# A diffusion layer on eight cores: halo mask folded into scale and shift in the tail, output weighed ahead, and ones multiplied by ones in three gaps of TensorE

## The chip, the cores and the metric

The program runs on the eight cores of one Trainium2 chip at once. Each core has TensorE (PE, matrix products; its weight loads are shown apart as PEld), VectorE (DVE), ScalarE (ACT), GpSimd (POOL) and SyncE (SP, which here only starts transfers). The engines run their own instruction streams and wait for one another by semaphores. No core waits for another: each computes a slice of the output by itself, repeating what it needs. The metric is device time in microseconds of the slowest core.

## The reference

One layer over 2048 latent tokens (a 32 x 64 grid) and 128 context tokens of 1024 channels: a normed input projection, a recurrent and a long-convolution branch, then what matters here, the tail:

```
x   = x + gate1 * (concat(rms_norm(o_r), rms_norm(o_h)) @ w_out)
xn2 = rms_norm(x, g_norm2) * (1 + scale2) + shift2
a, g = split(xn2 @ w_up, 2)          # 2 x 2816 channels
g   = 3x3 depthwise conv on the grid (latent), 3-tap conv (context)
x   = x + gate2 * ((gelu(g) * a) @ w_down)
y   = rms_norm(x, g_final)
```

Latent and context tokens have their own scale, shift and gate vectors. The convolution needs the neighbours of a core's tokens; at the two ends of the sequence they count as zero.

## The kernel before

A core owns 256 latent tokens (four grid rows) and 16 context tokens, 272 columns; with one grid row on either side and one context token on either side its window has 402 columns. Activations lie with channels on the partitions, in eight tiles (KM = 8) of 128 channels. Every matrix value is split into a high and a low part (`ah`/`al` of the activations, `w_hi`/`w_lo` of the weights), and a product is three matmuls: high by high, high by low, low by high.

The order of each engine's work is written out by hand in the function `tail`; nothing is scheduled. Its stages, in time:

- **Output projection** (L1915 to L1917): for each of eight output tiles m PE multiplies 24 tiles of weights; beside the first one it sums the squares of both branches by a matmul with `ones` (`add_squares`, L1857). VectorE makes `rstd` from the sums (`mean` L2091, ScalarE's square root L1956, `inverse` L2097), and then adds the scaled products to the residual `x` (L2121, L2124). ScalarE squares the new `x` (L1977) and splits the next weights, GpSimd makes their low part (L2039).
- **Second norm, scale and shift** (ScalarE L1980 to L1987, GpSimd L2041 to L2055, VectorE L2177 to L2181): for each tile k VectorE multiplies `x` by `rstd` into `mixed` (L2179, semaphore `scaled`). ScalarE scales and shifts the owned columns into `square` (two instructions, L1983, semaphore `shifted`). GpSimd scales and shifts the halo columns (three instructions, L2046), waits for itself (`halo_scaled`), and multiplies each of four halo pieces by 0 or 1, the `edge` mask (L2054, semaphore `halo_shifted`). ScalarE then copies the whole tile into `ah` (`high`, L1959) and VectorE subtracts to `al` (`low`, L2102, semaphore `in_ready`).
- **First products** (`first_products`, L1903): as each tile k becomes ready, PE runs nine matmuls on it, for the first gate piece, the first factor piece and the second gate piece.
- **FFN** (22 pieces f of gate and factor, then 16 half pieces of the down projection, all at L1871): PE works almost without a gap. VectorE convolves and subtracts the low parts, ScalarE evicts, applies Gelu and splits. In the down loop VectorE adds the product to `x` (L2107), ScalarE squares it (L2024), and GpSimd multiplies the odd tiles by the final gain (L2073).
- **Output**: after the last sum of squares, mean, root and reciprocal. VectorE then multiplies the even tiles by gain and `rstd` in one instruction per piece (L2206, eight of them), GpSimd the odd ones by `rstd` (L2080, four), and SP stores the tiles in pairs (L1848) as both of a pair are ready.

## Time and profile before

| what | value |
|---|---|
| median of the runs | 1424.84 us (lowest 1416.98) |
| time of the profiled execution | 1431.97 us |
| span of its slowest core (core 2), which the page shows | 1430.2 us |
| spans of the other cores | 1382.5 to 1415.8 us |
| busy on core 2 | PE 1256.8, DVE 893.1, ACT 712.6, POOL 421.3 us |
| the tail's first matmul to its last, core 2 | 1106.3 to 1420.2 us |

Times in the rows are microseconds from the start of the core's span, unless marked ns. A row of the timeline or of the chain of waits begins with start and duration; x4 at its end means four instructions merged. The granted clock (PEclk) is 1.00 for 2.4 GHz and 0.50 for 1.2 GHz.

### The profile page before, as it was taken

The page shows a single profiled execution, that of the slowest core. Times are in us where ns is not written, and L with a number is a line of the kernel's source. Part 1 is how long each engine was busy: PE and PEld are TensorE (multiplying, and loading weights), DVE is VectorE, ACT ScalarE, POOL GpSimd, SP SyncE. Part 2 cuts the span into 40 slices and gives each one's busy share as a digit, 9 for nine tenths or more (in the row PEclk, how much of TensorE's full clock was granted, in tenths as well). Part 3 has the DMA queues.
Part 4 walks back from the last instruction along what each step waited for, and adds up shares of the span by engine and source line. Part 5 has one row for each costly group of instructions (what it writes and reads, how often), then busy time and mean ns, then how long its engine had stood idle before and what let it go on. Part 6 is the DMA issues. An engine that isn't in the chain of part 4 may idle for free. (4 is left out here: it accounts for less than half of the span.)

```text
span 1430.2 us, 20925 instructions; the slowest of 8 cores (1382.5 to 1430.2 us)
## 1 busy us (share of the span) xinstructions
PE 1256.8 (88%) x7908; PEld 1063.3 (74%) x7908; DVE 893.1 (62%) x1433; ACT 712.6 (50%) x1271; POOL 421.3 (29%) x386
## 2 busy tenths in 40 slices
PE   5588999999999974889979997999967958999996
PEld 1376777777777762678868786887857847999986
DVE  5678468568568671545545654555633866999843
ACT  4563551551452622556747674766745335555531
POOL 4254322322322530031203202120313475232211
PEclk9589999999999987989999999999988989999998
DMA  8630021011111098765575857685653322444460
GB/s 268 186 134 30 27 59 67 35 51 67 48 57 47 1 229 232 232 186 168 165 233 174 233 145 223 190 233 163 201 153 121 124 73 75 152 143 147 152 202 32
DMA packets 125460, 195.17 MB, mean 136 GB/s; under 512 B 16622, under 2 KB 87662, under 8 KB 121710
## 3 DMA queue, kind: packets, MB, share of 16 engines
q1 hardware_dynamic: 116720, 158.63, 37.0%
q10 hardware_dynamic: 8640, 35.20, 8.1%
q8 instruction: 64, 1.05, 0.3%
q14 instruction: 36, 0.29, 0.1%
HBM read 146.63 MB, written 46.96 MB: 135 GB/s over the span
## 5 line engine op out<-in xcount | busy, mean ns | idle before, releaser
L1605 POOL TENSOR_TENSOR early<-early,home 128x512 f32<-128x512 f32 x64 | 85.1, 1335 | 316.2 <-ACT early L1553 316.0
L1871 PE MATMUL tail_banks<-tail_in_hi,tail_w_split 128*128 128x272 f32 (+1 forms) x656 | 148.8, 317 | 0.9 <-POOL tail_w_split L2039 0.9
L1054 PE MATMUL in_banks<-xh_rest,in_w_hi 128*128 128x512 f32 (+2 forms) x384 | 138.1, 360 | 0.0
L1054 PE MATMUL in_banks<-xl_rest,in_w_hi 128*128 128x512 f32 (+2 forms) x384 | 135.2, 352 | 0.0
L1054 PE MATMUL in_banks<-xh_rest,in_w_lo 128*128 128x512 f32 (+2 forms) x384 | 135.2, 352 | 0.0
L480 ACT ACTIVATE padded<-in_banks 128x384 f32<-128x384 f32 (+1 forms) x78 | 33.1, 468 | 163.4 <-PE in_banks L1054 73.9
L1871 PEld LDWEIGHTS tail_banks<-tail_in_hi,tail_w_split 128*128 128x128 f32 x656 | 112.6, 189 | 1.1 <-issue 1.1
L1871 PE MATMUL tail_banks<-tail_in_lo,tail_w_split 128*128 128x272 f32 (+1 forms) x328 | 103.9, 317 | 0.0
L1410 PE MATMUL conv_bank<-hy_spectrum,early 128*128 128x128 f32 x512 | 73.0, 295 | 25.6 <-DMA hy_spectrum<-swap_first_dram 23.0
L2136 DVE SCALAR_TENSOR_TENSOR ffn_hidden<-grid,tail_early,ffn_hidden 128x256 f32<-128x256 f32 x176 | 87.3, 496 | 7.7 <-ACT grid L2001 2.2
L1672 DVE COPY home<-filter_bank 64x512 f32<-64x512 f32 x64 | 44.5, 695 | 74.2 <-ACT home L1565 46.4
L1456 PE MATMUL filter_bank<-f_spectrum,early 128*128 128x128 f32 x512 | 68.7, 286 | 25.1 <-issue 20.7
L1444 PEld LDWEIGHTS filter_bank<-early 128*128 128x128 f32 x512 | 65.1, 198 | 33.0 <-issue 25.8
L1410 PEld LDWEIGHTS conv_bank<-hy_spectrum,early 128*128 128x128 f32 x512 | 66.7, 207 | 29.2 <-issue 25.4
L1456 PEld LDWEIGHTS filter_bank<-f_spectrum,early 128*128 128x128 f32 x512 | 63.9, 200 | 30.5 <-issue 28.1
L1665 DVE TENSOR_TENSOR hy_by_channel<-filter_bank,early 128x512 f32<-128x512 f32 x64 | 44.1, 691 | 67.1 <-PE filter_bank L1444 61.8
L1054 PE MATMUL in_banks<-xh_first,in_w_hi 128*128 128x512 f32 x160 | 71.1, 444 | 10.1 <-ACT y_own L488 5.6
L1444 PE MATMUL filter_bank<-early 128*128 128x128 f32 x512 | 69.6, 284 | 11.0 <-PEq L359 10.5
L1054 PEld LDWEIGHTS in_banks<-xl_rest,in_w_hi 128*128 128x128 f32 x384 | 72.3, 188 | 8.7
L1054 PEld LDWEIGHTS in_banks<-xh_rest,in_w_lo 128*128 128x128 f32 x384 | 72.2, 188 | 8.7
L1054 PEld LDWEIGHTS in_banks<-xh_rest,in_w_hi 128*128 128x128 f32 x384 | 72.2, 188 | 8.6
L140 POOL TENSOR_TENSOR in_w_hi<-in_w_whole,zero 128x1024 fp32r<-128x1024 f32 x20 | 43.6, 2180 | 113.3 <-PE in_banks L1054 83.1
(264 smaller groups left out, 3260.0 us busy)
## 6 DMA issues: line engine op xcount, KB each, us to landing
swap_f_first_dram<-hy_sent SPq DMA_DIRECT2D x64, 256.0 KB, 5.0
f_spectrum<-swap_f_first_dram SPq DMA_DIRECT2D x64, 256.0 KB, 4.8
swap_first_dram<-hy_sent SPq DMA_DIRECT2D x64, 256.0 KB, 4.2
hy_spectrum<-swap_first_dram SPq DMA_DIRECT2D x64, 256.0 KB, 4.8
tail_early<-w_up_in SPq DMA_DIRECT2D x29, 512.0 KB, 3.4
in_w_whole<-w_in_in SPq DMA_DIRECT2D x20, 512.0 KB, 4.1
home<-x_rows_in SPq DMA_DIRECT2D x17, 512.0 KB, 6.2
pre_dram<-in_result SPq DMA_DIRECT2D x8, 1088.0 KB, 6.0
```

The costliest lines, as they stand in the source:

```text
L140: nc.gpsimd.tensor_tensor(wb["hi"][:, u], wb["whole"][:], wb["zero"], ALU.add).then_inc(wb["hi_ready"], 1)
L480: last = nc.scalar.activation(padded[:, to:to + width], bank[:, first:first + width], ACT.Copy)
L1054: last = pe.matmul(by_tile(out, b), weight[:, u, k], in_block(first, rest, b, k), start=(k == 0 and j == 0), stop=(k == KM - 1 and j == 2))
L1410: last = pe.matmul(four(bank)[:, q], second_t[:, g], spectrum[:, g], start=True, stop=True)
L1444: last = pe.matmul(four(bank)[:, q], hidden[:, rt * P:rt * P + P], w3[:, f_order(order, turn)], start=True, stop=True)
L1456: last = pe.matmul(four(bank)[:, q], second_t[:, 4 * j + q], f_spectrum[:, 4 * j + q], start=True, stop=True)
L1605: nc.gpsimd.tensor_tensor(swapped[:, j % 2], swapped[:, j % 2], f_im[:, 4 * j:4 * j + 4], ALU.mult).then_inc(cross_ready, 1)
L1665: nc.vector.tensor_tensor(flat4(taps[:, j % 2]), filtered, flat4(decay[:, 4 * j:4 * j + 4]), ALU.mult).then_inc(out[stage], 1)
L1672: nc.vector.tensor_copy(to[64:128], filtered[64:128])
L1871: last = pe.matmul(out, weight[:, slot, i], value(k), start=(first and i == 0 and j == 0), stop=(final and i == tiles - 1 and j == 2))
L2136: last = nc.vector.scalar_tensor_tensor(out=lat, in0=grid[:, f % 2, dy:dy + OWN_LAT // GRID_W, dx:dx + GRID_W], scalar=tap_weight(f, dy, d ...
```

## The change

Six edits, all in `tail`:

- Four new VectorE instructions after the two branch norms make `edge_scale` and `edge_shift`: scale and shift already multiplied by the mask of either side. GpSimd then makes the halo of a tile in two instructions (scale and shift in one) in place of seven; the two context halo columns go to VectorE, two instructions of one column each.
- ScalarE's loop over tiles runs its copy into `ah` one tile behind its scale and shift; VectorE's subtraction runs two tiles behind its multiplication.
- `keep_busy(count)` lets PE multiply the constant `ones` by itself into a PSUM bank that is later started anew; nothing reads these products. It stands at the head of the tail (8), ahead of the last sum of squares of the second norm (10) and behind it (20).
- All eight tiles of the output are now weighed with the final gain in the down loop (x by gain into `x_weighed`), five by VectorE (0, 2, 4, 6, 7) and three by GpSimd (1, 3, 5); after the reciprocal one multiplication by `rstd` per tile is left.
- SP's waits for the output pairs follow that split.
- A square root of one column is placed on ScalarE ahead of the down loop.

```diff
@@ ScalarE, scale and shift of the second norm
-                for k in range(KM):
-                    act.wait_ge(scaled, k + 1)
-                    for to, at, m in OWN_PIECES:
-                        last = nc.scalar.activation(...)
-                    last.then_inc(shifted, 1)
-                    act.wait_ge(shifted, k + 1)
-                    act.wait_ge(halo_shifted, k + 1)
-                    high(square, k)
+                for k in range(KM + 1):
+                    if k < KM:
+                        act.wait_ge(scaled, k + 1)
...
+                        last.then_inc(shifted, 1)
+                    if k:
+                        act.wait_ge(shifted, k)
+                        act.wait_ge(halo_shifted, k)
+                        act.wait_ge(ctx_halo_shifted, k)
+                        high(square, k - 1)
@@ ScalarE, ahead of the down loop
                 split(n_down + SPLIT_SLOTS - 1)
+                nc.scalar.activation(rstd[:, FINAL, OWN:OWN + 1], rstd[:, FFN, 0:1], ACT.Sqrt)
@@ PE
+                def keep_busy(count):
+                    for _ in range(count):
+                        pe.matmul(sums[:, FINAL, :P], ones[:], ones[:], start=True, stop=True)
+
                 pe.wait_ge(ones_ready, 1)
+                keep_busy(8)
                 for m in range(KM):
...
                 add_squares(FFN, KM - 2)
+                keep_busy(10)
                 add_squares(FFN, KM - 1)
+                keep_busy(20)
                 first_products()
@@ GpSimd, halo
+                        pool.wait_ge(halo_factors, 1)
                         for k in range(KM):
                             pool.wait_ge(scaled, k + 1)
-                            for to, at, m in HALO_PIECES:
-                                last = nc.gpsimd.tensor_scalar(square[:, k, to], mixed[:, k, at], keep["scale2"][:, k, m:m + 1],
-                                                               mod[:, SHIFT2 + k, m:m + 1], ALU.mult, ALU.add)
-                            last.then_inc(halo_scaled, 1)
-                            pool.wait_ge(halo_scaled, k + 1)
-
-                            for at, width, step, side in (...):
-                                part = square[:, k, at:at + width]
-                                last = nc.gpsimd.tensor_scalar(part, part, edge[:, side:side + 1], None, ALU.mult)
+                            for to, at, m, side in HALO_PIECES:
+                                last = nc.gpsimd.tensor_scalar(square[:, k, to], mixed[:, k, at], edge_scale[:, k, side, m:m + 1],
+                                                               edge_shift[:, k, side, m:m + 1], ALU.mult, ALU.add)
                             last.then_inc(halo_shifted, 1)
@@ VectorE, after the branch norms
+                for side in range(2):
+                    nc.vector.tensor_scalar(edge_scale[:, :, side], keep["scale2"][:], edge[:, side:side + 1], None, ALU.mult)
+                    last = nc.vector.tensor_scalar(edge_shift[:, :, side], mod[:, SHIFT2:SHIFT2 + KM, :], edge[:, side:side + 1],
+                                                   None, ALU.mult)
+                last.then_inc(halo_factors, 1)
@@ VectorE, second norm
-                for k in range(KM + 1):
+                for k in range(KM + 2):
                     if k < KM:
                         nc.vector.tensor_tensor(mixed[:, k], x[:, k], rstd[:, FFN], ALU.mult).then_inc(scaled, 1)
-                    if k:
-                        low(square, k - 1, KM + k - 1)
+                        dve.wait_ge(scaled, k + 1)
+                        for to, at, m, side in CTX_HALO_PIECES:
+                            last = nc.vector.tensor_scalar(...)
+                        last.then_inc(ctx_halo_shifted, 1)
+                    if k >= 2:
+                        low(square, k - 2, KM + k - 2)
@@ VectorE, down loop and output
+                    if half and m in BY_VECTOR:
+                        dve.wait_ge(added, KM + m + 1)
+                        for of, at, _ in OWN_PIECES:
+                            last = nc.vector.tensor_scalar(x_weighed[:, m, of], x[:, m, at], params[:, gf0 + m:gf0 + m + 1],
+                                                           None, ALU.mult)
+                        last.then_inc(x_step, 1)
...
-                for m in range(0, KM, 2):
-                    for of, at, _ in OWN_PIECES:
-                        last = nc.vector.scalar_tensor_tensor(out=square[:, m, of], in0=x[:, m, at], ...)
-                    last.then_inc(y_ready[0], 1)
+                dve.wait_ge(x_step, len(BY_VECTOR))
+                for m in BY_VECTOR:
+                    nc.vector.tensor_tensor(square[:, m, :OWN], x_weighed[:, m], rstd[:, FINAL, :OWN],
+                                            ALU.mult).then_inc(y_ready[0], 1)
```

The order that results, first on GpSimd in the second norm (`tail_square` is `square`, `tail_early` holds `mixed` and the mask). Before, two of the eight tiles:

```order
L2046 TENSOR_SCALAR tail_square<-tail_early,scale,mod 128x64 x2
L2046 TENSOR_SCALAR tail_square<-tail_early,scale,mod 128x2
L2054 TENSOR_SCALAR tail_square<-tail_square,tail_early 128x64 x2
L2054 TENSOR_SCALAR tail_square<-tail_square,tail_early 128x1 x2
L2046 TENSOR_SCALAR tail_square<-tail_early,scale,mod 128x64 x2
L2046 TENSOR_SCALAR tail_square<-tail_early,scale,mod 128x2
```

and after, with what stands ahead of it and behind it, all eight tiles:

```order
L2055 TENSOR_TENSOR tail_w_split<-tail_early,tail_w_split 128x1024 x2
L2055 TENSOR_TENSOR tail_w_split<-tail_w_whole,tail_w_split 128x1024
L2063 TENSOR_SCALAR tail_square<-tail_early,edge_scale,edge_shift 128x64 x16
L2055 TENSOR_TENSOR tail_w_split<-tail_early,tail_w_split 128x1024
L2072 TENSOR_SCALAR line_part<-line,tail_early 128x16 x2
```

Seven instructions of a tile, 56 in all, have become two, 16 in all.

VectorE at the same place, before, from the reciprocal on (L2179 is the multiplication by `rstd`, L2102 the subtraction to `al`):

```order
L2097 RECIPROCAL rstd<-rstd 128x402
L2179 TENSOR_TENSOR tail_early<-residual,rstd 128x402 x2
L2102 TENSOR_TENSOR tail_in_lo<-tail_square,tail_in_hi 128x402
L2179 TENSOR_TENSOR tail_early<-residual,rstd 128x402
L2102 TENSOR_TENSOR tail_in_lo<-tail_square,tail_in_hi 128x402
```

and after:

```order
L2195 TENSOR_TENSOR tail_early<-residual,rstd 128x402
L2198 TENSOR_SCALAR tail_square<-tail_early,edge_scale,edge_shift 128x1 x2
L2195 TENSOR_TENSOR tail_early<-residual,rstd 128x402
L2198 TENSOR_SCALAR tail_square<-tail_early,edge_scale,edge_shift 128x1 x2
L2195 TENSOR_TENSOR tail_early<-residual,rstd 128x402
L2198 TENSOR_SCALAR tail_square<-tail_early,edge_scale,edge_shift 128x1 x2
L2112 TENSOR_TENSOR tail_in_lo<-tail_square,tail_in_hi 128x402
```

Three multiplications with their one-column pieces now stand ahead of the first subtraction, where two multiplications stood.

ScalarE ahead of the down loop, after the change (L1961 is the split of a weight piece):

```order
L2032 ACTIVATE hidden_hi<-ffn_hidden 128x272
L1961 ACTIVATE tail_w_split<-tail_early 128x1408
L2034 ACT_TABLE_LOAD
L2034 ACTIVATE rstd<-rstd 128x1
L1961 ACTIVATE tail_w_split<-tail_w_whole 128x1408
L1961 ACTIVATE tail_w_split<-tail_early 128x1408 x2
```

The table load that stood ahead of the last root (L1956) now stands behind the first of four splits.

## Rows read from the trace of the kernel before

**Rows 1.** Chain of waits, second norm: start, duration, engine, tile written, line, merged count.

```profile
1162.83 0.59 DVE tail_early L2179
...
1166.35 1.87 POOL tail_square L2046 x3
...
1168.31 1.43 POOL tail_square L2054 x4
...
1188.26 1.44 POOL tail_square L2054 x4
...
1190.98 0.84 PE tail_banks L1903 x3
```

**Rows 2.** Instruction groups, 1160 to 1192 us: count, busy us, mean ns, idle before.

```profile
L2046 POOL TENSOR_SCALAR tail_square<-tail_early,scale,mod 128x64 f32<-128x64 f32 x16 | 6.4, 407 | 2.2 <-DVE tail_early L2179 2.2
...
L1983 ACT ACTIVATE tail_square<-tail_early,mod,scale 128x256 f32<-128x256 f32 x8 | 4.7, 586 | 0.0
...
L2179 DVE TENSOR_TENSOR tail_early<-residual,rstd 128x402 f32<-128x402 f32 x8 | 4.5, 573 | 0.0
...
L1959 ACT ACTIVATE tail_in_hi<-tail_square 128x402 fp32r<-128x402 f32 x8 | 4.3, 539 | 16.2 <-POOL tail_square L2054 16.2
L1983 ACT ACTIVATE tail_square<-tail_early,mod,scale 128x16 f32<-128x16 f32 x8 | 3.1, 387 | 3.3 <-DVE tail_early L2179 3.3
```

**Rows 3.** Same view, GpSimd's two columns: 1163.3 to 1166.4, then 1166.3 to 1169.75.

```profile
L2046 POOL TENSOR_SCALAR tail_square<-tail_early,scale,mod 128x2 f32<-128x2 f32 x1 | 0.3, 339 | 0.0
...
L2046 POOL TENSOR_SCALAR tail_square<-tail_early,scale,mod 128x2 f32<-128x2 f32 x1 | 1.1, 1144 | 0.0
```

**Rows 4.** Timeline of PE, one tile's nine matmuls: first and last; bracket: idle and releaser.

```profile
1184.60 0.45 PE L1903 MATMUL tail_banks<-tail_in_hi,tail_w_split 128*128 128x402 f32 x1 [1.63 <-DVE tail_in_lo L2102]
...
1186.01 0.35 PE L1903 MATMUL tail_banks<-tail_in_hi,tail_w_split 128*128 128x402 f32 x1
```

**Rows 5.** Stretches: window, length, busy (count) PE PEld DVE ACT POOL, PEclk, DMA, GB/s.

```profile
1065.10:1068.90 3.80, 3.77 (x18) 3.80 (x19) 0.40 (x1) 1.18 (x2) 0.36 (x1) 0.50 0.02 8
...
1106.30:1111.50 5.20, 5.20 (x12) 3.84 (x13) 3.21 (x5) 5.20 (x11) 1.33 (x1) 0.50 0.97 402
...
1154.40:1158.00 3.60, 0.05 (x2) 0.04 (x1) 2.90 (x3) 0.62 (x2) 2.34 (x1) 1.00 0.27 81
...
1159.20:1167.70 8.50, 0.00 (x0) 0.00 (x0) 4.74 (x6) 2.69 (x6) 6.16 (x11) 0.51 0.22 75
1167.70:1172.90 5.20, 4.89 (x16) 4.37 (x17) 1.44 (x3) 1.38 (x4) 5.00 (x12) 0.50 0.00 0
```

**Rows 6.** Timeline around the tail's start.

```profile
1100.76 0.17 DVE L1721 SCALAR_TENSOR_TENSOR scale<-mod,params 128x16 f32<-128x16 f32 x1
...
1103.18 0.21 POOL L2030 MEMSET ones<- 128x128 f32 x1 [1.87 <-POOLq L1265]
...
1106.28 0.67 PE L1886 MATMUL tail_banks<-tail_in_hi,tail_w_split 128*128 128x402 f32 x1 [5.91 <-DVE tail_in_lo L2165]
```

**Rows 7.** Chain of waits behind the branch norms.

```profile
1118.93 0.59 DVE rstd L2091
...
1122.81 0.59 DVE tail_early L2121
```

**Rows 8.** Chain of waits at the down loop's start.

```profile
1357.64 6.09 DMA tail_early<-w_down_in
```

**Rows 9.** Timeline of the end.

```profile
1419.43 1.28 ACT L1956 ACT_TABLE_LOAD   x1
...
1420.23 0.44 DVE L2091 TENSOR_SCALAR rstd<-tail_banks 128x272 f32<-128x272 f32 x1 [1.37 <-PE tail_banks L1857]
...
1423.08 4.16 DVE L2206 SCALAR_TENSOR_TENSOR tail_square<-residual,tail_early,rstd 128x16 f32<-128x16 f32 x8
1423.12 3.14 POOL L2080 TENSOR_TENSOR tail_square<-tail_early,rstd 128x272 f32<-128x272 f32 x4 [2.95 <-DVE rstd L2097]
```

**Rows 10.** Instruction group, 1353 to 1357 us.

```profile
L2195 DVE TENSOR_TENSOR hidden_lo<-ffn_hidden,hidden_hi 128x272 fp32r<-128x272 f32 x1 | 0.4, 444 | 0.5 <-ACT hidden_hi L2017 0.5
```

More of the change, by code:

```diff
@@ L195 @@
               (slice(OWN_CTX, OWN), slice(HALO_LAT, BELOW), LAT)]
[L196 to L198 removed]
+HALO_PIECES = [(slice(HALO_AT, HALO_AT + HALO_LAT), slice(BELOW, WINDOW_LAT), LAT, 1),
+               (slice(HALO_AT + HALO_LAT, CTX_HALO_AT), slice(0, HALO_LAT), LAT, 0)]
+CTX_HALO_PIECES = [(slice(CTX_HALO_AT, CTX_HALO_AT + 1), slice(WINDOW_LAT, WINDOW_LAT + 1), CTX, 0),
+                   (slice(CTX_HALO_AT + 1, WINDOW), slice(WINDOW - 1, WINDOW), CTX, 1)]
 def in_proj(nc, sem, d, keep):
@@ L1789, in tail @@
         down_banks = banks[:, 4:6]
-        x_weighed = mixed[:, :KM // 2, :OWN]
+        x_weighed = mixed[:, :, :OWN]
+        BY_POOL = [1, 3, 5]
+        BY_VECTOR = [m for m in range(KM) if m not in BY_POOL]
         x_loaded = sem("x_own_loaded")
@@ L1845, in _ @@
                 for m in range(0, KM, 2):
-                    sp.wait_ge(y_ready[0], m // 2 + 1)
-                    sp.wait_ge(y_ready[1], m // 2 + 1)
+                    sp.wait_ge(y_ready[0], sum(done < m + 2 for done in BY_VECTOR))
+                    sp.wait_ge(y_ready[1], sum(done < m + 2 for done in BY_POOL))
                     sp.dma_start(d["y"][:, m:m + 2], square[:, m:m + 2, :OWN]).then_inc(y_stored, 16)
@@ L1979, in _ @@
                 root(FFN)
-                for k in range(KM):
-                    act.wait_ge(scaled, k + 1)
-                    for to, at, m in OWN_PIECES:
-                        last = nc.scalar.activation(square[:, k, to], mixed[:, k, at], ACT.Identity,
-                                                    bias=mod[:, SHIFT2 + k, m:m + 1], scale=keep["scale2"][:, k, m:m + 1])
-                    last.then_inc(shifted, 1)
-                    act.wait_ge(shifted, k + 1)
-                    act.wait_ge(halo_shifted, k + 1)
-                    high(square, k)
+                for k in range(KM + 1):
+                    if k < KM:
+                        act.wait_ge(scaled, k + 1)
+                        for to, at, m in OWN_PIECES:
+                            last = nc.scalar.activation(square[:, k, to], mixed[:, k, at], ACT.Identity,
+                                                        bias=mod[:, SHIFT2 + k, m:m + 1], scale=keep["scale2"][:, k, m:m + 1])
+                        last.then_inc(shifted, 1)
[4 more added lines that the diff above has]
+                        high(square, k - 1)
                 def evict(f):
@@ L2069, in _ @@
                     nc.gpsimd.tensor_tensor(out, out, line_part[:, 0], ALU.add).then_inc(line_ready, 1)
-                for m in range(1, KM, 2):
+                for m in BY_POOL:
                     pool.wait_ge(added, KM + m + 1)
                     for of, at, _ in OWN_PIECES:
-                        last = nc.gpsimd.tensor_scalar(x_weighed[:, m // 2, of], x[:, m, at], params[:, gf0 + m:gf0 + m + 1],
+                        last = nc.gpsimd.tensor_scalar(x_weighed[:, m, of], x[:, m, at], params[:, gf0 + m:gf0 + m + 1],
                                                        None, ALU.mult)
@@ L2077, in _ @@
                 pool.wait_ge(rstd_ready, FINAL + 1)
-                for m in range(1, KM, 2):
-                    pool.wait_ge(weighed, m // 2 + 1)
-                    nc.gpsimd.tensor_tensor(square[:, m, :OWN], x_weighed[:, m // 2], rstd[:, FINAL, :OWN],
+                pool.wait_ge(weighed, len(BY_POOL))
+                for m in BY_POOL:
+                    nc.gpsimd.tensor_tensor(square[:, m, :OWN], x_weighed[:, m], rstd[:, FINAL, :OWN],
                                             ALU.mult).then_inc(y_ready[1], 1)
@@ L2200, in _ @@
                     low_weights(number("down", (m, half)) + SPLIT_SLOTS)
+                    if half and m in BY_VECTOR:
[4 more added lines that the diff above has]
+                        last.then_inc(x_step, 1)
                 mean(FINAL)
                 inverse(FINAL)
-                dve.wait_ge(added, 2 * KM)
-                for m in range(0, KM, 2):
-                    for of, at, _ in OWN_PIECES:
-                        last = nc.vector.scalar_tensor_tensor(out=square[:, m, of], in0=x[:, m, at],
-                                                              scalar=params[:, gf0 + m:gf0 + m + 1],
-                                                              in1=rstd[:, FINAL, of], op0=ALU.mult, op1=ALU.mult)
-                    last.then_inc(y_ready[0], 1)
+                dve.wait_ge(x_step, len(BY_VECTOR))
+                for m in BY_VECTOR:
+                    nc.vector.tensor_tensor(square[:, m, :OWN], x_weighed[:, m], rstd[:, FINAL, :OWN],
+                                            ALU.mult).then_inc(y_ready[0], 1)
 def row_places(p):
```

13 lines of the change are left out of this document (6 added, 7 removed).

## Prediction

> **What bounds the kernel now.** I read the table of the page first: every core computes for itself, so only what lies on a core's own chain counts. Then the chain of waits from the output projection on. In the FFN it is PE at L1871 nearly without a break, which the change leaves alone. In the second norm PE hardly appears in it. There the chain starts with VectorE's first multiplication at 1162.83, goes through GpSimd for all eight tiles, in pieces of 1.87 (scale and shift) and 1.43 (mask), ends there at 1188.26 + 1.44, and reaches PE's products of the last tile at 1190.98 [rows 1]. So this stage takes 1190.98 - 1162.83 = 28.15 us, and GpSimd sets its pace: one tile in 1166.35 to 1169.74, 3.39 us. The reader is to see that PE, ScalarE and VectorE all wait for it.
>
> **The halo stage after.** GpSimd keeps two instructions of 64 columns per tile at 0.407 each [rows 2], 0.81 us in place of 3.39. What is late next? Per tile:
> - PE: nine matmuls from 1184.60 to 1186.01 and one more slot of about 0.18: 1.6 us at 2.4 GHz [rows 4].
> - ScalarE: 0.387 + 0.586 + 0.539 = 1.51 [rows 2].
> - VectorE: multiplication and subtraction at 0.573 each (same form and width) [rows 2], and two instructions of one column. These are not in the trace; the nearest is a small VectorE one of 0.17 [rows 6], so 0.34. Together 1.49.
>
> These three are nearly level, so the step can't fall below PE's 1.6. But GpSimd and VectorE hinder each other: GpSimd's two-column instruction takes 0.339 where VectorE does little beside it, and 1.144 where a subtraction and a multiplication run [rows 3]. If GpSimd gets nothing done during those, the step is 2 x 0.573 + 0.81 = 1.96, say 2.0. I take 1.8, between the ends and nearer to the blocked row, since VectorE's 0.34 of one-column work and its waits leave GpSimd room. The ends are 1.6 and 2.0.
>
> Until PE's first product: three multiplications with their columns (3 x 0.91 = 2.74), one subtraction (0.57), one GpSimd turn (0.81) in between: 4.1 us. Stage: 4.1 + 7 x 1.8 = 16.7 in place of 28.15, **11.45 us gained** (10.05 at a step of 2.0, 12.85 at 1.6). The added waits cost nothing of their own: the subtraction waits for the copy two tiles back, and what is queued behind it, the next multiplication, feeds GpSimd and ScalarE a tile ahead.
>
> The Trainium skill ("SBUF — State Buffer", Who interferes with whom) says that VectorE with two SBUF inputs and GpSimd reading SBUF exclude each other for the whole instruction; the row of 1.144 agrees, and by that rule alone the step would be 2.0.
>
> **The ones.** 38 multiplications of 128 columns. L1857, the other product with `ones`, stands in the trace at two matmuls for each one issued, so 76 matmuls. At 1.2 GHz 18 small ones took 3.77 us, 0.21 each [rows 5].
> - First gap: `ones` is set at 1103.18 + 0.21, PE starts at 1106.28 [rows 6]. Sixteen matmuls take 3.4 us, to about 1106.9, so the products start 0.6 later. The clock, 0.50 in that stretch, rose 5.2 us after PE had begun, and again 5.2 us after its first product of the second norm [rows 5]. Begun 2.85 earlier, real work runs 1.8 us at the low clock in place of 5.2: half of 3.4 is 1.7 won, 1.1 net. This brings the second branch mean at 1118.93 forward [rows 7].
> - Then the four new VectorE instructions of 16 columns lie ahead of 1122.81, on that chain [rows 7]: 4 x 0.17 = 0.7 lost [rows 6]. Net **+0.4, I take 0.3**. The ends: -1.3 (no earlier rise) and +0.6.
> - Second gap: PE idles 3.6 us at 1.00 [rows 5]; twenty matmuls at half of 0.21 take 2.1 and fit. Third: PE then idles 8.5 us and the clock falls to 0.51 [rows 5]; forty matmuls fill half of that, 4.2 of 8 us, and 3 to 4 us of idleness are left before the first product, a gap like the second, after which the clock was up. Should it fall, 5.2 us at half speed loses 2.6, of which PE's spare 7 x 0.2 hides 1.4. I charge **-0.5**, with ends 0 and -1.2.
>
> **The output.** Eight VectorE instructions took 4.16 us, beside four of GpSimd in 3.14 [rows 9]. After: five of VectorE at 0.444 (two SBUF inputs, same width) [rows 10], 2.2 alone; three of GpSimd at 3.14 / 4 = 0.785, 2.4. Beside each other 2.2 at best, 4.6 in turns at worst. I take 3.3: before, the two engines overlapped partly as well. **Gain 0.9** (2.0 to -0.4). By the rule just named they would take turns and the output would gain nothing; the overlap of 4.16 with 3.14 speaks against so strict a form.
>
> **What costs nothing.** The weighing by VectorE: about half a microsecond per tile in the down loop, where PE has 8 us of work per tile; for tile 7 it stands ahead of the mean at 1420.23, before which VectorE idled 1.37 [rows 9]. The early table load: the late one ran from 1419.43 to 1420.71, already beside the mean's end at 1420.67, so nothing is won [rows 9]. It delays two splits by 1.4, but the third waits for a load of 6.09 us from 1357.64 [rows 8] that is started by the split ahead of it; without that cover it would cost 1.4. GpSimd's fewer halo instructions end earlier, and its next weight split waits for ScalarE anyway.
>
> **The sum.** 11.45 + 0.3 - 0.5 + 0.9 = 12.15, say 12.2. The profiled execution took 1431.97, its core's span 1430.2, so 1419.8 for that one. It lies 7.1 above the median of 1424.84, from which the same gain gives **1412.6**. All cores run the same tail, so the slowest gains what the others gain.
>
> **Rivals.**
> 1. *Free overlap.* The step is PE's 1.6, the clock stays up, output at its best: 12.85 + 0.6 + 2.0 = 15.4, 1409.4. For it: the three engines are level. Against: the row of 1.144. Chance 0.12.
> 2. *Strict turns* between VectorE and GpSimd: step 2.0, PE's spare then hides a low clock, output -0.4: 10.05 + 0.3 - 0.4 = 9.95, 1414.9. For it: the same row. Against: the output's overlap. 0.15.
> 3. *The ones do nothing for the clock* (the change doesn't do what it says): first gap -1.3, halo -1.2: 11.45 - 2.5 + 0.9 = 9.85, 1415.0. For it: nobody has seen such products here. Against: the clock rose beside any matmul so far. 0.06.
> 4. *GpSimd starves*: each of its two instructions waits out a whole VectorE turn of 1.5, step 3.0, stage 25.1: 3.05 + 1.2 = 4.25, 1420.6. For it: the two-column instruction sat through two VectorE instructions in a row. Against: VectorE soon waits for GpSimd itself and leaves room. 0.07.
> 5. *Slower*: the engines of a tile fall into series, multiplication, one-column work, GpSimd, copy, subtraction, 0.57 + 0.34 + 0.81 + 0.54 + 0.57 = 2.8, and each GpSimd instruction sits out 0.8 more (1.144 less 0.339): step 4.4, stage 34.9, 6.75 lost less 1.2: 1430.4. It decides from a step of (28.15 - 4.1 + 1.2) / 7 = 3.6 on. Against: the copies now run a tile behind and the subtractions two. 0.03.
>
> **The numbers.** My forecast has 0.57, 1412.6. The lower end takes rival 1 with the spread of the runs below the median (1424.84 - 1416.98 = 7.9): 1401. The upper end takes rivals 2 and 3 with the 7.1 by which the profiled run lies above, and rival 4 with half of it: 1424. A measurement of this kernel can tell about 2%, 28 us, from no change, and no case comes near: faster by more than 2% has 0.04 (spread on top of rival 1), slower 0.02, within 2% 0.94.
>
> **What would show it.** In the changed profile: GpSimd's halo group at 16 instructions of about 0.4 to 0.7; PE's products of the second norm spaced 1.6 to 2.0 apart and ending 16 to 18 us after the first multiplication; the granted clock 1.00 by about 1109 in that run's terms, 5 to 6 us after `ones` is set, and 1.00 through most of the first products; the output's VectorE group at 3 to 3.5 us. Wrong would be: a GpSimd instruction of over 1 us in most tiles, PE waiting for its own ones, or a weight load that ends the waits in the FFN now that the work ahead of it is shorter.

## The result, and the profile after

The changed kernel takes 1403.66 us (median of 20 runs, 1397.03 to 1478.54), the kernel before 1418.86 in 20 runs on the same chip. Runs in which one die worked at a lower granted clock are left out of the comparisons, and the one profile that is of such a run (E3's) shows the same stages on its undisturbed cores 0 to 3. The ratio is 0.9898, 95% interval 0.9879 to 0.9917: **faster by 14.5 us, 11.8 to 17.2**. The forecast of 1412.6 in 1401 to 1424 was made for a gain of 12.2 us, from a median before of 1424.84 in three runs. Of the 8.9 us between forecast and result 6.0 are that median, which twenty runs put at 1418.86.

The page's first line of the changed kernel:

```profile
span 1401.8 us, 21063 instructions; the slowest of 8 cores (1374.9 to 1401.8 us)
```

The two profiled spans are 28.4 us apart, but that isn't the change: on the slowest core `ones` is set at 1103.2 us before and at 1089.9 after, and the code ahead of it is the same. So all that follows compares the tail alone, from `ones` to the end of the span. Its medians over the eight cores of one profiled execution each, in us, from start to start (E1 to E11 are the experiments below):

| kernel | `ones` to first output product | to VectorE's first add | last add to second norm's first multiplication | to PE's first product | to its last product | output to end | whole tail |
|---|---|---|---|---|---|---|---|
| before | 3.1 | 16.25 | 5.7 | 4.9 | 24.6 | 7.1 | 324.85 |
| changed | 3.7 | 16.15 | 5.7 | 3.7 | 13.3 | 6.4 | 311.7 |
| E1 no ones | 3.1 | 17.2 | 6.5 | 3.7 | 13.6 | 6.5 | 313.45 |
| E2 old halo | 3.7 | 14.9 | 5.7 | 4.9 | 24.5 | 6.5 | 323.7 |
| E3 old output | 3.7 | 16.1 | 5.7 | 3.7 | 13.3 | 7.1 | 312.6 |
| E4 33 ones | 3.7 | 15.9 | 5.7 | 3.7 | 11.7 | 6.4 | 310.35 |
| E5 no setting back | 3.7 | 16.05 | 5.7 | 3.2 | 13.25 | 6.5 | 311.45 |
| E6 columns on GpSimd | 3.7 | 16.0 | 5.7 | 4.15 | 15.7 | 6.5 | 314.95 |
| E7 factors in two waits, 33 | 3.7 | 16.1 | 5.7 | 3.7 | 11.7 | 6.4 | 310.35 |
| E8 as E7, no first ones | 3.1 | 16.7 | 5.7 | 3.7 | 11.75 | 6.5 | 310.75 |
| E9 factors in one wait, 33 | 3.7 | 14.9 | 5.7 | 3.7 | 11.7 | 6.45 | 309.55 |
| E10 no setting back, 31 | 3.7 | 16.05 | 5.7 | 3.2 | 13.1 | 6.45 | 311.75 |
| E11 factors early, 33 | 3.7 | 15.0 | 5.7 | 3.7 | 11.75 | 6.5 | 309.5 |

The stages left out differ by 0.1 at most between the medians (adds 34.3, last product of the down-projection to output 5.2), except for the FFN with the down-projection, 223.3 to 223.9, where single cores of most of these kernels, before too, take 2 to 3 us more. A stage agrees over the cores to 0.4, mostly to 0.2, unless the text says otherwise; the time to the first add varies by up to 0.8 to either side before, 0.5 in E1 and 0.4 at most in the others. The first two columns vary against each other from core to core, so their sum is read core by core: `ones` to VectorE's first add has medians of 19.3 before, 19.65 with the change, 20.3 in E1, 18.6 in E2, E9 and E11, and 19.8 in E7 and E8.

The tail is 13.15 us shorter: 12.5 in the second norm, 0.7 in the output, 0.2 in the FFN, which is within its spread, and 0.3 lost ahead of the first add.

**Second norm.** The chain of waits of the changed kernel, core 6 (start, duration, engine, tile written, line), answers [rows 1]:

```profile
1149.91 0.59 DVE tail_early L2195
...
1152.95 0.51 DVE tail_in_lo L2112
1153.46 0.14 issue
1153.60 12.70 PE tail_banks L1907 x66
```

GpSimd is gone from the chain. VectorE leads to PE's first product, and from there PE works without a break to the end. The groups of instructions of this stage, 1149 to 1168 us, answer [rows 2] (count, busy us, mean ns, idle before):

```profile
L2063 POOL TENSOR_SCALAR tail_square<-tail_early,edge_scale,edge_shift 128x64 f32<-128x64 f32 x16 | 10.7, 689 | 2.3 <-DVE tail_early L2195 2.3
...
L2112 DVE TENSOR_TENSOR tail_in_lo<-tail_square,tail_in_hi 128x402 fp32r<-128x402 f32 x8 | 4.7, 582 | 0.6 <-ACT tail_in_hi L1970 0.6
L2195 DVE TENSOR_TENSOR tail_early<-residual,rstd 128x402 f32<-128x402 f32 x8 | 4.6, 571 | 0.0
L1970 ACT ACTIVATE tail_in_hi<-tail_square 128x402 fp32r<-128x402 f32 x8 | 4.2, 526 | 0.3 <-issue 0.3
L2198 DVE TENSOR_SCALAR tail_square<-tail_early,edge_scale,edge_shift 128x1 f32<-128x1 f32 x16 | 3.6, 269 | 0.3
```

VectorE's step is 1.47 us (1153.37 to 1154.84, start to start of two multiplications), and its instructions stand back to back in it. ScalarE's copy now waits 0.3 in all, 16.2 before.

GpSimd's mean of 689 ns hides two kinds. Its two instructions of one tile, by the same view over 1156.0 to 1156.9 and over 1157.1 to 1157.35, and VectorE's timeline beside them (start, duration):

```profile
L2063 POOL TENSOR_SCALAR tail_square<-tail_early,edge_scale,edge_shift 128x64 f32<-128x64 f32 x1 | 1.1, 1115 | 0.0
L2063 POOL TENSOR_SCALAR tail_square<-tail_early,edge_scale,edge_shift 128x64 f32<-128x64 f32 x1 | 0.4, 391 | 0.0
...
1155.81 0.57 DVE L2112 TENSOR_TENSOR tail_in_lo<-tail_square,tail_in_hi 128x402 fp32r<-128x402 f32 x1
1156.31 0.56 DVE L2195 TENSOR_TENSOR tail_early<-residual,rstd 128x402 f32<-128x402 f32 x1
1156.91 0.45 DVE L2198 TENSOR_SCALAR tail_square<-tail_early,edge_scale,edge_shift 128x1 f32<-128x1 f32 x2
```

The long one starts at 1155.94, beside the subtraction, and ends at 1157.05, 0.18 after the multiplication; the short one runs beside the one-column instructions. On every core five of the eight tiles have a GpSimd instruction of 1.11 to 1.22, and all of these end 0.18 or 0.19 after VectorE's multiplication. So GpSimd is held for the length of VectorE's pair, and it fills the same 1.47 us a tile as VectorE, without idle time.

**The clock there.** Stretches on core 6 (window, length, busy (count) of PE, PEld, DVE, ACT, POOL, then PEclk, DMA share, GB/s):

```profile
1147.90:1149.90 2.00, 2.00 (x20) 2.00 (x20) 1.97 (x1) 0.00 (x0) 0.46 (x1) 1.00 0.23 37
1149.90:1150.90 1.00, 0.55 (x5) 0.36 (x4) 0.96 (x4) 0.38 (x2) 0.22 (x1) 1.00 1.00 389
1150.90:1153.60 2.70, 0.00 (x0) 0.03 (x1) 2.63 (x9) 2.59 (x8) 2.70 (x5) 1.00 0.06 23
1153.60:1154.90 1.30, 1.30 (x7) 1.30 (x8) 1.26 (x5) 1.30 (x5) 1.30 (x3) 0.75 0.00 0
1154.90:1156.90 2.00, 2.00 (x8) 1.98 (x8) 1.94 (x6) 1.72 (x4) 2.00 (x3) 0.50 0.00 0
1156.90:1157.90 1.00, 1.00 (x6) 1.00 (x5) 0.99 (x4) 0.99 (x3) 1.00 (x3) 0.62 0.00 0
1157.90:1158.90 1.00, 1.00 (x8) 1.00 (x7) 0.96 (x4) 0.85 (x3) 1.00 (x3) 1.00 0.00 0
```

The third ones keep the clock at 1.00 (2.4 GHz) where it stood at 0.51 before [rows 5]. They end at 1150.45; PE then idles 3.15 us, and soon after it begins again the clock is at 0.50 (1.2 GHz) and stays low to about 1157.7 (the 0.62 of that stretch). On cores 1 and 2 it doesn't fall, and first to last product take 11.8 us; five cores take 13.3, core 7 14.4.

**Ahead of the first add.** PE on core 6 around its first output product at 1093.6 (window, length, PE busy (count), PEclk, DMA share, GB/s), answers the second line of [rows 5]:

```profile
1093.00:1094.90 1.90, 1.90 (x9) 0.50 0.98 406
1094.90:1096.90 2.00, 2.00 (x7) 0.67 0.96 402
1096.90:1097.90 1.00, 1.00 (x5) 1.00 0.91 352
```

The 0.67 of the second stretch puts the rise at 1096.2, 6.3 us after `ones` is set; on core 2 before, read in the same way, it took 8.3. Over the cores it took 3.3 to 6.3, median 3.8, and 5.9 to 9.3, median 7.7, before. Yet the first add comes 0.3 later. The timeline of VectorE and GpSimd there shows where the gain went (start, duration):

```profile
1106.20 2.67 DVE L2107 RECIPROCAL rstd<-rstd 128x402 f32<-128x402 f32 x1 [0.61 <-ACT rstd L1967]
1108.90 0.72 DVE L2181 TENSOR_SCALAR edge_scale<-scale,tail_early 128x16 f32<-128x16 f32 x1
1109.54 0.22 DVE L2182 TENSOR_SCALAR edge_shift<-mod,tail_early 128x16 f32<-128x16 f32 x1
...
1109.95 0.56 DVE L2131 TENSOR_TENSOR tail_early<-tail_banks,rstd 128x402 f32<-128x402 f32 x1
...
1107.20 2.39 POOL L2055 TENSOR_TENSOR tail_w_split<-tail_early,tail_w_split 128x1024 fp32r<-128x1024 f32 x1 [4.12 <-ACT tail_w_split L1961]
```

The first factor instruction takes 0.72, the second 0.22, and the first ends (1109.62) when GpSimd's subtraction of weights ends (1109.59); it is so on all eight cores. From 1108.87 to 1109.95 the four cost 1.08 us.

**The output**, answers [rows 9]: VectorE's five and GpSimd's three instructions, 3.54 in place of 4.16 us.

```profile
1395.39 3.54 DVE L2232 TENSOR_TENSOR tail_square<-tail_early,rstd 128x272 f32<-128x272 f32 x5
1395.44 2.84 POOL L2090 TENSOR_TENSOR tail_square<-tail_early,rstd 128x272 f32<-128x272 f32 x3 [20.37 <-DVE rstd L2107]
```

### The profile page after: what moved, and what is told of

It is laid out like the page before. It is cut to its first block and busy times, and to the rows that moved or that the text cites. A ratio compares the mean times of both kernels' runs of the same rounds, so it can differ in the third digit from the quotient of the medians.

```text
span 1401.8 us, 21063 instructions; the slowest of 8 cores (1374.9 to 1401.8 us)
## 1 busy us (share of the span) xinstructions
PE 1256.7 (90%) x7984; PEld 1066.8 (76%) x7984; DVE 898.9 (64%) x1460; ACT 712.2 (51%) x1272; POOL 405.9 (29%) x343
## 3 DMA queue, kind: packets, MB, share of 16 engines
q8 instruction: 64, 1.05, 0.3%
## 5 line engine op out<-in xcount | busy, mean ns | idle before, releaser
L1606 POOL TENSOR_TENSOR early<-early,home 128x512 f32<-128x512 f32 x64 | 85.3, 1337 | 312.6 <-ACT early L1554 312.4
```

What stands on the lines that cost most here:

```text
L1606: nc.gpsimd.tensor_tensor(swapped[:, j % 2], swapped[:, j % 2], f_im[:, 4 * j:4 * j + 4], ALU.mult).then_inc(cross_ready, 1)
```

## The experiments

"The second norm" is from VectorE's first multiplication to the start of PE's last product of the first three tiles: 29.5 us before, 17.0 with the change. Whole-kernel ratios are to the kernel before on the same chip; their intervals are 0.3 to 0.7% to either side, so a us or two is read from the tail's stages. E5 and E6 were run once each, for the profile alone.

### E1: without the ones

```diff
-                keep_busy(8)
...
-                keep_busy(10)
...
-                keep_busy(20)
```

> The changed kernel without its three groups of ones on TensorE; all else as in the change. Stage A is the second norm, from VectorE's first multiplication to TensorE's last product of the first three tiles (29.5 us before, 17.0 with the change); stage B is from the first output product to VectorE's first add. Theory 1, the halo edits carry the gain and the ones are worth little: A is 17 to 18.5 us, TensorE starting it at 1.2 GHz; B is longer than with the ones by 0 to 1.5; the whole kernel is within 2 us of the changed one. Rival, the ones hold the clock for the whole second norm: A is 20 us or more and the kernel 3 to 6 us slower than the changed one.

Measured: the second norm 17.3, the kernel's ratio 0.9948 (0.9901 to 0.9995). Theory 1 holds: with no ones the second norm keeps all but 0.3 of the gain. The whole tail is 1.75 longer than with the ones: the start (20.3 to the first add against 19.65) loses 0.65, the second norm 0.3, and 0.8 is lost in the second gap, which neither theory had named. Stretches on core 0 across that gap, columns as before:

```profile
1136.20:1137.20 1.00, 0.00 (x0) 0.00 (x0) 1.00 (x1) 0.00 (x0) 1.00 (x1) 1.00 0.00 0
1137.20:1138.20 1.00, 0.00 (x0) 0.00 (x0) 0.72 (x2) 0.25 (x1) 0.15 (x1) 1.00 0.00 0
1138.20:1139.20 1.00, 0.66 (x1) 0.50 (x2) 0.00 (x0) 1.00 (x2) 0.00 (x0) 0.63 0.71 221
1139.20:1140.20 1.00, 1.00 (x2) 0.00 (x0) 0.00 (x0) 0.23 (x1) 0.69 (x1) 0.50 0.78 303
```

The clock falls just as PE comes back to the last sum of squares, whose matmuls then run at half speed. It did so on cores 4 and 5 before (6.5 us) and not on the other six (5.7, the fall came at the end of that sum or after it); without ones but with the rest of the change on seven of eight, and 0.6 us later on the eighth. In none of the profiles with ones in this gap did it fall there.

### E2: without the halo edits

```diff
-                            for to, at, m, side in HALO_PIECES:
-                                last = nc.gpsimd.tensor_scalar(square[:, k, to], mixed[:, k, at], edge_scale[:, k, side, m:m + 1],
+                            for to, at, m in HALO_PIECES:
+                                last = nc.gpsimd.tensor_scalar(square[:, k, to], mixed[:, k, at], keep["scale2"][:, k, m:m + 1],
...
```

and the masks behind it, the factors, the one-column instructions and the order of copies and subtractions, all as before.

> The changed kernel with the halo edits undone (no edge factors, GpSimd's seven instructions a tile, ScalarE's copy not set back); ones and output edits stay. Theory 1: the second norm, first multiplication to last product, is 29.5 us again as before, and the kernel is within 1.5 us of the kernel before, since ones and output are worth some 1 us together. Rival, the ones gave a good part of the gain through the clock: the second norm is 25 to 27 us and the kernel 3 to 5 us faster than before.

Measured: the second norm 29.4, ratio 1.0012 (0.9973 to 1.005). Theory 1 holds: without these edits there is no gain to be seen in the whole kernel, and 1.15 in the tail. It also isolates the factors: the first add comes 18.6 us behind `ones`, 19.65 with them. So they cost 1.05, as the 1.08 of the timeline has it, and the ones alone gain 19.3 - 18.6 = 0.7.

### E3: without the output edits

```diff
-                    nc.vector.tensor_tensor(square[:, m, :OWN], x_weighed[:, m], rstd[:, FINAL, :OWN],
-                                            ALU.mult).then_inc(y_ready[0], 1)
+                        last = nc.vector.scalar_tensor_tensor(out=square[:, m, of], in0=x[:, m, at],
+                                                              scalar=params[:, gf0 + m:gf0 + m + 1],
+                                                              in1=rstd[:, FINAL, of], op0=ALU.mult, op1=ALU.mult)
```

and the rest of the output, the weighing and the early table load, as before.

> The changed kernel with the output edits undone (x not weighed ahead by VectorE, no early square root table, output as before); halo edits and ones stay. Theory 1: from VectorE's first output instruction to the end 7.1 us instead of 6.4, all else as with the change, the kernel 0.5 to 0.9 us slower than the changed one. Rival, the weighing ahead costs in the down-projection what it gives at the end: that stage is 0.5 to 0.8 us shorter than with the change and the sum is zero.

Measured: output to end 7.1, the FFN with the down-projection 223.3 in both. Theory 1 holds: 0.7 us, and the weighing ahead costs nothing that is seen.

### E4: 33 ones in the third gap

```diff
-                keep_busy(20)
+                keep_busy(33)
```

> The changed kernel with 33 products of ones in the third group instead of 20, which fills the 3.15 us of idle time between the last of them and the first product of the second norm. Theory 1, the clock falls because of that idle time: TensorE holds 2.4 GHz on all cores, first to last product take 11.8 us on all of them (now 13.3 on most cores), and the slowest core ends 1.0 to 1.8 us earlier. Rival, the clock falls for another reason (the nine-matmul steps wait for their inputs): 13.3 us as now. Second rival, the ones end late and push the first product: it starts 0.3 us or more later and the gain is lost.

Measured: 11.7 to 11.8 on all eight cores, PE's first product as early as before (3.7). Theory 1 holds. Core 6, columns as before:

```profile
1138.00:1139.50 1.50, 1.50 (x16) 1.50 (x15) 1.46 (x5) 1.38 (x5) 1.50 (x3) 1.00 0.05 16
1139.50:1141.00 1.50, 1.25 (x11) 1.09 (x10) 1.46 (x5) 1.50 (x5) 1.50 (x3) 1.00 0.00 0
1141.00:1142.50 1.50, 1.50 (x11) 1.49 (x10) 1.46 (x5) 1.43 (x4) 1.50 (x3) 1.00 0.00 0
```

The ones now reach to the first product at 1140.72, PEclk is 1.00 throughout, and a tile takes 1.49: the first product of the eighth tile starts at 1151.16, seven steps later. So the low clock of the changed kernel costs 13.3 - 11.7 = 1.6 us on most cores.

### E5: copies and subtractions not set back

```diff
-                for k in range(KM + 1):
-                    if k < KM:
+                for k in range(KM):
...
-                        high(square, k - 1)
+                    high(square, k)
...
-                    if k >= 2:
-                        low(square, k - 2, KM + k - 2)
+                    if k:
+                        low(square, k - 1, KM + k - 1)
```

> The changed kernel with the order of the second norm as before: ScalarE copies a tile in the turn that shifts it, and VectorE subtracts one tile behind the multiplication, not two. Theory 1, the setting back is what lets VectorE and GpSimd run ahead: from tile to tile the wait goes round multiplication, GpSimd's pair, copy, subtraction, and VectorE's step is 1.7 to 2.0 us where it is 1.47 with the change; first multiplication to last product 18 to 20 us (17.0). Rival, the folded masks alone do it and the order is worth nothing: step 1.5, 17.0 us or less.

Measured: 3.2 + 13.25, the second norm 16.45, less than with the change. The stage that theory 1 gave was missed. Its step, though, was there: VectorE and GpSimd go two tiles in 3.44 us, 1.72 each. PE, at 0.50 for its first tiles, fell behind that pace and had work waiting from there on, so the step was hidden, and the first product came 0.5 earlier. On core 2, where the clock didn't fall, the products took 13.1 all the same. What the setting back is worth with the clock up stayed open; E10 answers it.

### E6: one-column products on GpSimd

```diff
-                            for to, at, m, side in HALO_PIECES:
+                            for to, at, m, side in HALO_PIECES + CTX_HALO_PIECES:
...
-                        for to, at, m, side in CTX_HALO_PIECES:
-                            last = nc.vector.tensor_scalar(...)
```

> The changed kernel with the two one-column products of each tile on GpSimd again (four instructions a tile with folded masks) instead of VectorE. Theory 1, the gain comes from what GpSimd no longer has to do, instruction by instruction: its four take 2.0 to 2.6 us a tile and set the step; first multiplication to last product 20 to 24 us. Rival, folding the masks, which halves the chain on GpSimd, is all: the step stays at 1.5 to 1.7 and the stage at 17 to 18.5 us.

Measured: the second norm 19.9, GpSimd busy throughout. Its groups, 1130 to 1151 us:

```profile
L2062 POOL TENSOR_SCALAR tail_square<-tail_early,edge_scale,edge_shift 128x1 f32<-128x1 f32 x16 | 10.0, 637 | 0.0
L2062 POOL TENSOR_SCALAR tail_square<-tail_early,edge_scale,edge_shift 128x64 f32<-128x64 f32 x16 | 6.7, 426 | 2.3 <-DVE tail_early L2194 2.3
```

(10.0 + 6.7) / 8 = 2.09 us a tile, theory 1's step; the stage is a hair below its range. Of the 12.5 us that the second norm gained, folding the masks (with the setting back) gives 29.5 - 19.9 = 9.6, and moving two one-column products to VectorE 2.9. The 637 again mixes two kinds. The same view over 1135.15 to 1136.0 and, last line, over 1136.25 to 1137.2:

```profile
L2062 POOL TENSOR_SCALAR tail_square<-tail_early,edge_scale,edge_shift 128x64 f32<-128x64 f32 x2 | 0.8, 392 | 0.0
L2062 POOL TENSOR_SCALAR tail_square<-tail_early,edge_scale,edge_shift 128x1 f32<-128x1 f32 x1 | 0.3, 336 | 0.0
...
L2062 POOL TENSOR_SCALAR tail_square<-tail_early,edge_scale,edge_shift 128x1 f32<-128x1 f32 x1 | 1.1, 1140 | 0.0
```

The first one-column instruction of most tiles sits beside VectorE's subtraction and multiplication, starting at 1136.12 and 1136.61, and is held as the 64-column one is in the change. Where nothing holds it, one column takes 0.34 and 64 take 0.39.

### E7: factors in VectorE's two waits for the root, 33 ones

```diff
                 for norm in (RNN, HYENA):
                     mean(norm)
+                    nc.vector.tensor_scalar(edge_scale[:, :, norm], keep["scale2"][:], edge[:, norm:norm + 1], None, ALU.mult)
+                    last = nc.vector.tensor_scalar(edge_shift[:, :, norm], ...)
                     inverse(norm)
```

and the four behind the loop left out.

> The changed kernel with 33 products of ones in the third group and with VectorE's four factor instructions put into its two waits for ScalarE's root (two in each), not behind the second reciprocal. Theory 1, the two gains add: first output product to first add 14.8 to 15.2 us (16.15 with the change, 14.9 without factors), first to last product of the second norm 11.7; from `ones` to the end 309.0 us where the change has 311.7; 2 to 3 us faster than the change. Rival, the waits for the root are too short (0.61 each) and the instructions push the reciprocals: 15.6 or more, 309.8 us.

Measured: 16.1, in the rival's range but not for its reason; the two gains didn't add. VectorE and GpSimd on core 1:

```profile
1095.64 0.56 DVE L2101 TENSOR_SCALAR rstd<-tail_banks 128x402 f32<-128x402 f32 x1
1096.13 1.86 DVE L2179 TENSOR_SCALAR edge_scale<-scale,tail_early 128x16 f32<-128x16 f32 x1
1097.90 0.22 DVE L2180 TENSOR_SCALAR edge_shift<-mod,tail_early 128x16 f32<-128x16 f32 x1
1098.04 2.65 DVE L2107 RECIPROCAL rstd<-rstd 128x402 f32<-128x402 f32 x1
...
1095.52 2.43 POOL L2055 TENSOR_TENSOR tail_w_split<-tail_w_whole,tail_w_split 128x1024 fp32r<-128x1024 f32 x1 [1.34 <-ACT tail_w_split L1961]
```

The wait isn't too short; the first factor instruction takes 1.86 us, to 1097.99, and GpSimd's subtraction runs to 1097.95; on all eight cores the two end within 0.04 us of each other. In the second wait, where GpSimd is idle, two took 0.23 each and the reciprocal wasn't late.

### E8: as E7, without the first ones

```diff
-                keep_busy(8)
```

> As the run with moved factors and 33 ones, but without the first group of ones. Theory 1, the first group pays its 0.6 us back and a little over by the earlier clock: without it the first product stands at 3.1 us behind `ones` (3.7), the first add 1.1 later behind the first product, sum 0.3 to 0.6 us longer than with it; all later stages equal. Rival, the first group is a loss once the factors are out of the chain: sum equal or shorter without it.

Measured: 3.1 + 16.7 = 19.8, with the first ones 3.7 + 16.1 = 19.8. The rival holds here: they pay nothing back, because the chain to the first add goes through VectorE's hold by GpSimd, whose subtraction PE's clock doesn't move: it starts 7.0 us behind `ones` on every core of both runs. They gave 0.7 where nothing held VectorE (E2 against before) and 0.65 behind four factor instructions (E1).

### E9 and E11: all four factors where GpSimd is idle, 33 ones

E9 puts all four into the second wait for the root:

```diff
                     mean(norm)
+                    if norm == HYENA:
+                        for side in range(2):
+                            nc.vector.tensor_scalar(edge_scale[:, :, side], keep["scale2"][:], edge[:, side:side + 1], None, ALU.mult)
+                            last = nc.vector.tensor_scalar(edge_shift[:, :, side], ...)
                     inverse(norm)
```

E11 puts them ahead of VectorE's first subtractions of the tail.

> 33 products of ones in the third group, and all four factor instructions of VectorE in its second wait for ScalarE's root, where GpSimd has no subtraction running. Theory 1, the first factor instruction is held until GpSimd's running subtraction of weights ends (in the run with two of them in the first wait it took 1.86 us to 1097.99, GpSimd's ran to 1097.95): here four take 0.14 each from start to start, fit into the wait of 0.61, and the first output product to the first add takes 14.9 to 15.2 us (16.1); from `ones` to the end 309.2 us. Rival, the first instruction that reads the factors' operands is slow by itself: it takes 0.7 us or more again, the second reciprocal starts 0.4 us or more late, 15.5 us or more.

> 33 products of ones, and the four factor instructions of VectorE at the tail's start, ahead of its first subtractions, where GpSimd is idle and VectorE later waits for ScalarE. Theory 1: 0.14 each from start to start, some 0.6 us for all four, which VectorE's later waits (0.31, 0.31 and 1.26) absorb: first output product to first add 14.9 to 15.2 us. Rival, TensorE's first output products are paced by these subtractions: 0.5 us longer, 15.4 to 15.7.

Measured: 14.9 and 15.0, both as theory 1 said, and the tails are 309.55, where 309.2 was expected, and 309.5. E9, VectorE on core 7:

```profile
1092.74 0.58 DVE L2101 TENSOR_SCALAR rstd<-tail_banks 128x402 f32<-128x402 f32 x1
1093.24 0.23 DVE L2181 TENSOR_SCALAR edge_scale<-scale,tail_early 128x16 f32<-128x16 f32 x1
...
1093.65 0.23 DVE L2182 TENSOR_SCALAR edge_shift<-mod,tail_early 128x16 f32<-128x16 f32 x1
1093.93 2.67 DVE L2107 RECIPROCAL rstd<-rstd 128x402 f32<-128x402 f32 x1
```

GpSimd's next subtraction started at 1094.93 there. The same first instruction that took 0.72 and 1.86 takes 0.23, and the reciprocal starts 1.19 behind the mean, as it does without factors (1.17 in the changed kernel's first norm). These two beat both kernels in the tail, by 2.2 us against the change and 15.3 against before. The ratios to the kernel before, 0.9904 (0.9865 to 0.9943) and 0.9889 (0.9821 to 0.9957), show the second but can't show the first.

### E10: not set back, 31 ones

Both edits of E5, and `keep_busy(31)` in the third gap.

> The order of the second norm as before (no setting back) with 31 products of ones, so that the clock is up when the first product comes. Theory 1, without the setting back VectorE's step is 1.72 us (two tiles in 3.44, as in the run with 20 ones), which the low clock hid there: now TensorE waits for it; first to last product 13.0 to 13.6 us, first multiplication to last product 16.3 to 16.8, against 15.4 with the setting back and 33 ones. Rival, the setting back is worth nothing at either clock: 11.7 and 15.0 us.

Measured: 13.1, the second norm 16.35 against 15.4 in E4: theory 1. GpSimd's pairs of tiles on core 1:

```profile
1136.46 2.38 POOL L2060 TENSOR_SCALAR tail_square<-tail_early,edge_scale,edge_shift 128x64 f32<-128x64 f32 x4 [1.08 <-DVE tail_early L2192]
1139.91 2.37 POOL L2060 TENSOR_SCALAR tail_square<-tail_early,edge_scale,edge_shift 128x64 f32<-128x64 f32 x4 [1.08 <-DVE tail_early L2192]
1143.37 2.37 POOL L2060 TENSOR_SCALAR tail_square<-tail_early,edge_scale,edge_shift 128x64 f32<-128x64 f32 x4 [1.08 <-DVE tail_early L2192]
```

3.45 us for two tiles, with 1.08 in which GpSimd waits for VectorE. The setting back is worth 1 us with the clock up, and cost 0.5 in the change as it was made.

## Why the prediction was right or wrong

- **What a measurement can tell: the step that failed.** The prediction summed a gain of 12.2 us and then answered with no difference that could be told: 0.94 for a time within 2%, because "A measurement of this kernel can tell about 2%, 28 us, from no change". That figure had no row behind it. Twenty runs of each kernel gave an interval of 0.19% to either side, 2.7 us, and the sum's own 12.2 us, 0.86%, is more than four times that. The measured 14.5 us, 1.02%, is within 2% but clear of no change.
- **The size of the sum: near, in part by luck.** 12.15 was summed and 12.9 measured in the stages that it names (12.5, -0.3, 0.7). Behind that stand errors of both signs: 2.2 more from the step and 0.4 more from the way to the first product, less 1.1 from the clock, 0.6 from the start and 0.2 from the output.
- **The cause: right.** GpSimd paced the second norm, and taking five of its seven instructions a tile away gave nearly all: 12.4 us of the tail's 13.15 (E2).
- **The step of the halo stage: mis-sized, below its lower end.** Said 1.8 with ends 1.6 and 2.0; it was 1.47 for VectorE and 1.49 for PE. VectorE's own sum of 1.49 was right. PE's 1.6 "floor" wasn't: the 1.41 between the starts of the first and last of nine matmuls [rows 4] held a first matmul that had waited (0.45). What was added for the hindrance, 0.3 over VectorE's 1.49, wasn't there, though the hold was: in five of eight tiles one GpSimd instruction took over 1.1 us, which is the sign of being wrong that the prediction had named ("a GpSimd instruction of over 1 us in most tiles"). It cost nothing because the other one ran beside VectorE's one-column instructions, and the two together filled just VectorE's 1.47. No run frees GpSimd further; VectorE's instructions, back to back at their usual length, speak for VectorE as what set the step. The Trainium skill's rule ("SBUF — State Buffer", Who interferes with whom) that VectorE with two SBUF inputs and a GpSimd reading SBUF exclude each other fits the hold: the held instruction ends 0.18 after VectorE's multiplication. Turns of whole recorded durations, 1.97 with GpSimd's 0.407 each, came out 0.5 too long: of GpSimd's time about half lay beside VectorE's pair.
- **The clock behind the third ones: wrong in kind.** "a gap like the second, after which the clock was up" was charged 0.5, at most 1.2. PE idled 3.15 us, as forecast (3 to 4), and the clock fell on six cores of eight; E4 prices it at 1.6, with none of it hidden, as PE's 1.49 has no spare beside VectorE's 1.47. The second gap itself wasn't safe. In the kernel before the clock stood at 0.51 from 1159.2 on [rows 5], at most 1.3 us after PE had come back from that gap at 1157.96, and on all eight cores it fell within 1.5 us of that return or ahead of it; in E1 it fell as PE came back on seven.
- **The start: sign wrong.** Said +0.3, was -0.3. The ones were worth 0.7, against 1.1 said. The factors cost 1.05, against 0.7 said from the 0.17 of a small instruction elsewhere [rows 6]. What was missed is a hold: GpSimd has its subtraction running. The first factor instruction took 0.72 to 1109.62 beside GpSimd's end at 1109.59, 1.86 to 1097.99 beside 1097.95, and 0.23 in E9 where GpSimd was idle. The Trainium skill ("SBUF — State Buffer", Who interferes with whom) says that a `tensor_scalar` of VectorE can run in a mode that takes the ports it shares with GpSimd, and that whichever of the two issues first then blocks the other for its whole instruction; the rows agree. The reciprocal and the mean, on the other hand, ran beside the same subtractions at their usual length.
- **The output: right in size.** 0.9 said, 0.7 measured (E3).
- **What was costed at nothing**: the weighing and the early table load were nothing (E3; last product of the down-projection to output 5.2 before and after). The second ones were nothing by the medians, but they took away the 0.8 that two cores had lost.
- **The rivals.** Free overlap came nearest for the second norm in its step and, in E4, its clock, but not in its mechanism, as GpSimd was held. Strict turns, starving and series fell with the step of 1.47; starving was right for one of GpSimd's two instructions. That the ones do nothing for the clock fell too: in E4 they hold it as long as they last, and at the tail's start it rises 3.8 us behind `ones` in place of 7.7.

## What to carry to other kernels

Where an engine off to the side paces a stage, count its instructions, not its elements: where nothing held it, GpSimd took 0.34 us for one column and 0.39 for 64, and folding masks into factors made ahead (with the setting back) took some 10 us out of eight tiles. Read its mean by what ran beside each instruction before it is taken as a price. Put small VectorE instructions where GpSimd has nothing long running, and not just where VectorE waits; and fill a gap ahead of matmuls to its end, or don't count on the clock behind it. And take what a measurement can tell from the interval of many runs, or read the stage itself, before a gain of under 1% is called no difference.

## What the runs showed of the hardware that was not expected

- A VectorE `tensor_scalar` of 128x16, 0.23 us alone, took 0.72 and 1.86 when GpSimd's 2.4 us subtraction of two SBUF tiles was running, each time to its end within 0.04 us (changed kernel and E7, all cores).
- GpSimd's `tensor_scalar` took 0.34 us for one column and 0.39 for 64 where nothing held it (E6). Beside two VectorE instructions of two SBUF inputs in a row it took 0.96 to 1.26 at either width and ended 0.13 to 0.27 after the second of them (changed kernel, E5 and E6, all cores).
- After PE had idled some 3 us the clock fell on some cores and not on others of the same run, with the same instructions (changed kernel, third gap of 3.15 us: six fell, two held; E5, 2.7 us: seven fell, one held).
